# w_down read in rows of 4 KB instead of pieces of 8 KB

## What was changed

The source of a w_down unit is now two blocks of 128 neighbouring rows; partition p gets row p of each block, 4 KB each. The unit covers the same 256 rows, the same 1 MB of HBM, as before. TensorE turns the hidden columns in their natural order, with no stride of two. The destinations, the units' order, the semaphores and the matmuls of `down` stay.

```diff
@@ unit_source
-            return w_down[0].rearrange("(d p c) n -> d p c n", p=P, c=2)[u - U_DOWN]
+            c0 = 2 * (u - U_DOWN)
+            return w_down[0].rearrange("(c p) n -> p c n", p=P)[:, c0:c0 + 2, :]
@@ turn_hidden
                 for b in range(4):
-
-                    first = b // 2 * 2 * P + b % 2
-                    ins = nc.tensor.transpose(bank[g % 2][:, b * P:(b + 1) * P],
-                                              hidden[g % 2][:, first:first + 2 * P - 1:2], ident[:])
+                    ins = nc.tensor.transpose(bank[g % 2][:, b * P:(b + 1) * P], hidden[g % 2][:, b * P:(b + 1) * P], ident[:])
```

## The program it belongs to

```python
h = rmsnorm(x, g_mlp_pre[i])
ff = jnp.square(jax.nn.relu(h @ w_up[i])) @ w_down[i]
x = x + rmsnorm(ff, g_mlp_post[i])
```

## The kernel as it stood

| what | before |
|---|---|
| time, median of 3 runs | 166.13 us (164.91 to 166.19) |
| the profiled execution's own time | 165.01 us |
| its span, slowest of the 8 cores | 163.2 us (162.0 to 163.2) |
| TensorE busy | 147.8 us, 91% |
| VectorE, ScalarE busy | 74.3 us, 72.4 us |
| DMA packets, bytes, mean rate | 8849, 49.70 MB, 305 GB/s |
| SyncE's DMA queue, share of 16 engines' span | 90.7% |
| matmuls of `down` (L1058) | 128, about 0.6 us each |

### Profiler output for the unedited kernel

The page is one execution under the profiler, slowest core; times in us unless marked ns, Lnnn a source line. Parts: engine busy times, 40 slices in busy tenths (PEclk is TensorE's granted clock), DMA queues, the critical chain, the costliest instruction groups (busy, mean ns, idle before and its releaser), DMA issues.

```text
span 163.2 us, 2237 instructions; the slowest of 8 cores (162.0 to 163.2 us)
## 1 busy us (share of the span) xinstructions
PE 147.8 (91%) x885; PEld 68.6 (42%) x885; DVE 74.3 (46%) x100; ACT 72.4 (44%) x96; POOL 17.6 (11%) x44
## 2 busy tenths in 40 slices
PE   6999999999999999999998989999999999766640
PEld 2289344344446444633554655555334333121110
DVE  0027999889042877869456764931202000000021
ACT  3396989855468465494929494050023000000010
POOL 6247000030300010100001204200000000000010
PEclk9999999999999999999999999999999999999996
DMA  3999999999999999999998999999999999999602
GB/s 124 253 303 321 345 342 349 347 301 333 306 297 279 399 328 309 318 349 337 346 331 321 317 289 311 317 327 353 313 359 325 357 353 341 323 355 302 228 0 64
DMA packets 8849, 49.70 MB, mean 305 GB/s; under 512 B 1042, under 2 KB 1699, under 8 KB 3848
## 3 DMA queue, kind: packets, MB, share of 16 engines
q1 hardware_dynamic: 8540, 49.02, 90.7%
q0 software_dynamic: 160, 0.40, 1.2%
q10 hardware_dynamic: 140, 0.15, 0.3%
HBM read 49.29 MB, written 0.27 MB: 304 GB/s over the span
## 4 chain that ended last, share of the span: by engine, by line
PE 49%; issue 36%; DMA 4%; ACT 3%; POOL 2%; DVE 2%; POOLq 0%; SPq 0%; DVEq 0%
PE bank L850 13%; PE bank L883 11%; DMA x_tok<-in_x_dram 4%; PE bank L937 4%; PE bank L866 4%; PE bank L816 2%; PE bank L891 2%; PE bank L860 2%; PE bank L823 2%; PE bank L1020 2%; POOL stat L435 2%; PE bank L827 1%; ACT split L482 1%; PE bank L892 1%; PE bank L921 1%
## 5 line engine op out<-in xcount | busy, mean ns | idle before, releaser
L642 DVE SCALAR_TENSOR_TENSOR split<-raw,stat,split 128x1024 f16<-128x1024 f32 (+1 forms) x12 | 21.6, 1816 | 5.2 <-ACT split L482 5.2
L1058 PE MATMUL bank<-split,hT 128*64 128x512 f32 x88 | 20.1, 597 | 3.9 <-DMA split<-in_w_down_dram 3.9
L850 PE MATMUL bank<-hT,split 128*128 128x512 f16 x96 | 22.0, 379 | 0.4 <-DVE split L633 0.4
L883 PE MATMUL bank<-split,hT 128*128 128x512 f16 x96 | 21.9, 379 | 0.0
L633 DVE SCALAR_TENSOR_TENSOR split<-raw,stat,split 128x1024 f16<-128x1024 f32 (+1 forms) x17 | 19.9, 1216 | 1.3 <-ACT split L472 1.3
L472 ACT ACTIVATE split<-raw,stat 128x1024 f16<-128x1024 f32 (+1 forms) x17 | 17.7, 1090 | 3.9 <-DMA raw<-in_w_in_dram 3.8
L482 ACT ACTIVATE split<-raw,stat 128x1024 f16<-128x1024 f32 (+1 forms) x14 | 19.1, 1385 | 0.0
L435 POOL TENSOR_TENSOR stat<-stat 128x1 f32<-128x1 f32 x6 | 6.3, 1056 | 108.9 <-DVE stat L666 108.9
L507 ACT ACTIVATE prob<-bank 128x512 f32<-128x512 f32 x1 | 0.6, 597 | 32.8 <-PE bank L1058 32.8
L797 DVE TENSOR_TENSOR mgg<-bank,rows 128x512 f32<-128x512 f32 x1 | 0.7, 692 | 30.8 <-ACT prob L507 30.8
L850 PEld LDWEIGHTS bank<-hT,split 128*128 128x128 f16 x96 | 9.2, 98 | 12.3 <-issue 1.8
(11 more groups left out here) (136 smaller groups left out, 165.4 us busy)
## 6 DMA issues: line engine op xcount, KB each, us to landing
raw<-in_w_up_dram SPq DMA_DIRECT2D x13, 1024.0 KB, 14.6
split<-in_w_down_dram SPq DMA_DIRECT2D x11, 1024.0 KB, 23.5
raw<-in_w_in_dram SPq DMA_DIRECT2D x8, 1024.0 KB, 13.1
split<-in_w_out_dram SPq DMA_DIRECT2D x4, 1024.0 KB, 19.0
raw<-in_w_down_dram SPq DMA_DIRECT2D x3, 1024.0 KB, 9.8
x_tok<-in_x_dram SPq DMA_DIRECT2D x4, 512.0 KB, 7.0
x_tok<-in_w_up_dram SPq DMA_DIRECT2D x2, 1024.0 KB, 12.1
split<-in_w_up_dram SPq DMA_DIRECT2D x1, 1024.0 KB, 13.8
```

Of the source, the lines that this page charges most:

```text
L642: nc.vector.scalar_tensor_tensor(out=to[:, 1, part], in0=raw_slot(u)[:, part], scalar=g_up_ws[:, c:c + 1], in1=to[:, 0, part], op0=ALU.mul ...
L850: ins = nc.tensor.matmul(score_bank(p)[:], in_chunk(S_K, w, c)[:, p * P:(p + 1) * P], hT[:, a, c, :], start=c == 0 and n == 0, stop=c == K ...
L883: ins = nc.tensor.matmul(v_bank(t)[:], hT[:, a, c, t * P:(t + 1) * P], in_chunk(S_V, w, c), start=c == 0 and n == 0, stop=c == KC - 1 and ...
L1058: ins = nc.tensor.matmul(ff_bank[h * TOK:(h + 1) * TOK, :], aT[:, c, :], direct(u)[0][:, place:place + HALF], start=c == 0, stop=u == UNIT ...
```

## Timing with the edit

Slower: a run takes 0.68% more time than it did.

| | before | changed |
|---|---|---|
| time, median of 14 runs each | 165.11 us (164.73 to 168.37) | 166.58 us (166.06 to 168.05) |
| ratio | | 1.0068, 95% interval 1.0035 to 1.0101 |
| profiled execution: time, span | 165.01, 163.2 us | 167.22, 165.4 us |
| cores of that execution | 162.0 to 163.2 us | 161.2 to 165.4 us |

The change makes the kernel slower by 0.7%, about 1.1 us. The median before is now 165.11 us, 1 us less than the three runs ahead of the prediction gave.

What follows compares the result with a forecast made beforehand. The prediction took the w_down weight stream to set the end, with full DMA engines. The turning got nothing and smaller pieces 0 us, leaning to +0.3, giving 166.3 us, within 164.8 to 168.3 us.

Steps and rivals of the forecast that it cites:

- What bounds the kernel: End of the kernel: from about 140 us `down` groups wait for w_down; only a chain of some 6.5 us follows the last matmul.
- The turning is worth nothing: Turning of the hidden activations, before the wait for w_down: it only loses a stride, so it was given nothing.
- The cost of a piece of 4 KB: w_down stream: twice as many pieces, half the size; no cost seen above the rate's scatter, 0 us, leaning to +0.3.
- slower rival: w_down stream: fixed cost per piece, 5% real, last unit 2.5 us later, 168.6 us; slower by over 1%: chance 0.29.
- Against 322 GB/s: w_out among w_up, mean 333 GB/s, against 8 KB pieces' 322 between 40 and 60 us: gain of about 2.5 us.
- Smaller pieces fill the engines more evenly: Faster side, w_down stream: a group's unit could land earlier, worth under 1 us; faster by over 1%: chance 0.17.
- The DMA engines are full: End of the w_down stream: the DMA engines are full, at 344 GB/s, so filling them more evenly gains under 1 us.

## Review

### Why the prediction was right in its verdict, and what its sum missed

**The main cause.** The new source of w_down, rows of 4 KB in place of pieces of 8 KB, makes the whole loss, and nothing gives it back. With that source alone (the old turning kept, so that the turned rows don't fit w_down and the output is another) the kernel took 1.012 of the time before (1.007 to 1.017); with the new turning alone 0.998 (0.995 to 1.001). How it costs is shown on the chips where the kernel before takes 168.1 and 168.2 us: the stream of w_down, which sets the end, is slower. On one of them it moved 330.5 GB/s from 105 to 125 us, and 337.2 when the first half of w_down kept its pieces of 8 KB. Over the whole of w_down it was 331.8 against 337.5 GB/s (the second with the turning alone changed, on the other chip), worth 0.9 us over 16.8 MB, and the mean core ended 1.0 us later. On the chips at 165.2 us, where the 0.7% was measured, this way from the rows to the loss is not shown: the rate from 105 to 150 us is 337.9 GB/s before and after. With pieces of 2 KB it did fall there, to 323.2, worth 2.3 us, and the kernel took 1.023; but those pieces also come in another order of addresses.

**What bounds the kernel.** The prediction had the arrival of w_down set the end, with a short chain behind it. The step held: nothing but w_down's arrival moved the end. In the changed kernel's slowest core the last whole unit let TensorE go on at 155.14 us instead of 152.96, and from the norm's first instruction to the end it is 6.5 us before and 6.6 us now. "The turning is worth nothing" held as well: alone it measured 0.998, with 1 in the interval.

**The cost of a piece of 4 KB.** This is the step that failed in size. The prediction found no cost of smaller pieces above the scatter of the rate and put the term at 0, leaning to +0.3 us. The measured shift is 0.7%, about 1.1 us, and where the rate shows it, the stream loses 1.7% over the whole of w_down and 2.0% from 105 to 125 us on one chip, between the 0 that the prediction took and the 5% of its slower rival; the direction was the rival's. It had read the cost from stretches of 6 us with half of their bytes in small pieces. These scatter by 10%, and can't show 2%. (Against 322 GB/s the same working gives a gain of 3.3 us, where it says about 2.5.) A stretch of 45 us, averaged over eight cores, is steadier: pieces of 8 KB came out at 337.9 and 337.5 on two chips. But the changed kernel came out at 337.9 and 331.8, so two kernels are to be compared on one chip.

**Luck in the number.** The forecast of 166.3 us lies only 0.3 us under the measured 166.58. It was made from a median before of 166.13 us, which came out at 165.11 over 14 runs. As a shift, the forecast was +0.2 us; measured was +1.1, by the ratio. The base, 1 us too high, made up for most of the missing term.

**"Smaller pieces fill the engines more evenly."** Nothing of this gain was seen. In no kernel with smaller pieces, from half of w_down in 4 KB to all of it in 2 KB, did the mean core end earlier than before.

**"The DMA engines are full."** This was read as the limit of the engines, and so a packet's fixed cost looked like the only way to lose. It is not their limit. In the changed kernel, from 91 to 95 us, core 0 streams faster while core 1, its neighbour, which issued its units of w_up 1.3 us later, has less in its queue. Stretches of core 0 and of core 1:

```profile
core 0: us, PE busy (x) PEld busy (x) DVE busy (x) ACT busy (x) POOL busy (x), PEclk, DMA share, GB/s
91.00:93.00 2.00, 2.00 (x19) 1.99 (x19) 1.45 (x2) 1.21 (x3) 0.00 (x0) 1.00 1.04 438
93.00:95.00 2.00, 2.00 (x11) 1.24 (x11) 1.22 (x5) 2.00 (x2) 0.55 (x1) 1.00 1.01 410
...
core 1: us, PE busy (x) PEld busy (x) DVE busy (x) ACT busy (x) POOL busy (x), PEclk, DMA share, GB/s
91.00:93.00 2.00, 2.00 (x13) 0.97 (x10) 1.93 (x3) 0.01 (x1) 0.43 (x1) 1.00 0.88 254
93.00:95.00 2.00, 2.00 (x15) 1.55 (x14) 0.90 (x3) 1.92 (x4) 0.38 (x1) 1.00 0.99 324
```

A busy share of 1.0 goes with 438 GB/s here and with 337 in core 0's stream of w_down, before and after the change: so the share must also count time in which a packet waits. The Trainium skill, "HBM Reference", section "Specifications (TRN2)", says that the two cores of a domain share its bandwidth, about 358 GB/s each with both streaming and about 425 GB/s for one alone. The sharing fits these rows: the pair moves 692 and 734 GB/s together, and each core some 338 while all stream w_down. No run here has a core alone, and the 438 GB/s came while the neighbour still moved 254. The section's advice to judge a DMA-bound change with both cores of the pair active fits this case. The Trainium skill, "Perfetto Trace Analysis", section "DMA Optimizations", says that making transfers larger, from 2 KB to 4 or 8 KB, can raise the throughput; here, with transfers of 1 MB all along, going the other way with the pieces lost 2.0% of the rate from 8 to 4 KB on one chip, and 4.4% from 8 to 2 KB on another, where the order of addresses changed with the size.

**Who pays.** The prediction looked at one core. On the chips at 165.2 us the fastest core ended as before, the slowest 1.5 us later, and neighbours 2.3 us apart instead of 1.0. In 13 executions a core's deviation from the mean went against its neighbour's (correlation -0.73; -0.35 in the 8 executions before). Part of it begins ahead of w_down. At about 88 us each core issues the first of the last four units of w_up, which TensorE reads as they land, some earlier, some later, in every kernel. The SyncE queue's rows of the latest and the earliest core, first with the new source alone, then with the new turning alone:

```profile
core 1 of [0, 1, 2, 3, 4, 5, 6, 7], span 166.1 us
89.97 0.33 SPq L368 DMA_DIRECT2D raw<-in_w_up_dram  x1
...
core 5 of [0, 1, 2, 3, 4, 5, 6, 7], span 162.6 us
87.44 0.33 SPq L368 DMA_DIRECT2D raw<-in_w_up_dram  x1
...
core 6 of [0, 1, 2, 3, 4, 5, 6, 7], span 165.2 us
89.43 0.33 SPq L368 DMA_DIRECT2D raw<-in_w_up_dram  x1
...
core 0 of [0, 1, 2, 3, 4, 5, 6, 7], span 165.4 us
87.79 0.33 SPq L368 DMA_DIRECT2D raw<-in_w_up_dram  x1
```

With 8 KB pieces the core that was 1.6 us late there ends with the other; with 4 KB rows the one that was 2.5 us late ends 3.5 us behind (on another chip). Over the eight cores of a trace this time and the span correlate by 0.21 and 0.32 with pieces of 8 KB, and by 0.75, 0.90 and 0.73 in the three traces of the 4 KB source. In the three other traces with all of w_down in small pieces it is 0.78, 0.91 and 0.80; with half of w_down in 4 KB, -0.13 for the first half, 0.57 and 0.91 for the last. These are correlations over eight cores each, not a cause that an experiment isolated.

**What stays open.** On the chips at 165.2 us the rate from 105 to 150 us is the same before and after (337.9), and the lower rate shows only from 85 to 105 us (306.0 against 318.1 GB/s, 0.24 MB or 0.7 us), where late cores have emptied their queue. Most of that can't be the doing of the 4 KB rows. Before 100 us no core of the changed kernel moves a piece of that size, as the equal counts under 2 KB and under 8 KB show (core 2, 85 to 100 us):

```profile
DMA packets 613, 4.49 MB, mean 299 GB/s; under 512 B 66, under 2 KB 66, under 8 KB 66
```

By 98 us 0.15 of the 0.24 MB is lost already (310.4 against 321.9 GB/s from 85 to 98 us), and since the start of the span both kernels have moved the same 31.1 MB. What is left is 298 against 311 GB/s from 98 to 105 us, 0.09 MB or 0.3 us, in one trace with 8 KB pieces against one of the changed kernel and one of its source alone (293). Where the rest of the 0.7% arises on these chips isn't settled. Nor is it settled why all cores pay on one chip and the later neighbour on another. Whether half of the change costs half in time was tried only on chips where the whole cost 0.4%, too little to tell.

### What to carry to other kernels

Where the weight stream sets the end, keep the pieces as large and the addresses as dense as the layout allows; a consumer that can pick its columns with a stride for nothing, as the turning does here, is a cheap price for it. The order of addresses can matter more than the count of packets: dense 4 KB rows, two transfers for each unit, cost 1.1%, every other 4 KB row 3.6%, with the same 11,010 packets. And judge a stream by its GB/s over a long stretch on all cores and by the spans of all cores, on one chip, not by the busy share of the engines nor by the slowest core alone.

### What was not expected of the hardware

- Leaving out every other 4 KB row took the stream of w_down from 333.2 to 318.4 GB/s in the mean of the cores, all of it on one core of each pair (305 and 339 GB/s on cores 4 and 5).
- A single core moved 438 GB/s with its engines as "full" as at 337 GB/s, while its neighbour had less to do.
- Chips differ by more than the change: the kernel before took 165.1 to 165.3 us on some and 168.1 to 168.2 us on others. The stream of w_down in pieces of 8 KB is not where they part, 337.9 GB/s on one of the first and 337.5 on one of the second (there with the turning alone changed). By 98 us the traces of the second kind had moved 30.6 to 30.7 MB, those of the first 30.9 to 31.1.
- SyncE got less far ahead with more pieces. The last half unit, issued at 124.19 us in the slowest core before, was issued at 137.60 us in the changed kernel's, still 20 us ahead of its matmuls, with the DMA engines at a share of 1.00 all the while, so the rows show no wait that it cost:

```profile
137.60 1.73 SPq L374 DMA_DIRECT2D x_tok<-in_w_down_dram  x1
```
